# A table and its spilled rows, padded from 46 to 48 rows per half

**Profile.** The page is one execution under the profiler, slowest core; times in us unless marked ns, Lnnn a source line. Parts: engine busy times, 40 slices in busy tenths (PEclk is TensorE's granted clock), DMA queues, the critical chain, the costliest instruction groups (busy, mean ns, idle before and its releaser), DMA issues.

```text
span 1046.3 us, 14096 instructions; the slowest of 8 cores (1035.5 to 1046.3 us)
## 1 busy us (share of the span) xinstructions
PE 905.0 (86%) x4970; PEld 782.2 (75%) x4970; DVE 622.8 (60%) x699; ACT 378.8 (36%) x487; POOL 395.5 (38%) x222
## 2 busy tenths in 40 slices
PE   3662999999899999999999998988978996975875
PEld 2321689998798999999996775856946995965654
DVE  4421755552594415351246678776887666799986
ACT  7501443331213343221354271351550433643443
POOL 3300241221002133330656237264163475765454
PEclk9875769999999999999999998999989998988888
DMA  7354712222501223314651141241333575545552
GB/s 246 113 151 119 239 44 72 65 70 96 161 2 61 84 72 94 82 41 138 208 175 51 33 149 61 81 131 51 101 118 137 154 228 201 197 154 171 165 211 109
DMA packets 44844, 126.54 MB, mean 121 GB/s; under 512 B 12184, under 2 KB 16152, under 8 KB 44392
## 3 DMA queue, kind: packets, MB, share of 16 engines
q1 hardware_dynamic: 35880, 120.86, 35.8%
q10 hardware_dynamic: 8896, 4.78, 1.7%
HBM read 115.80 MB, written 9.83 MB: 120 GB/s over the span
## 4 chain that ended last, share of the span: by engine, by line
PE 50%; DVE 21%; DVEq 7%; DMA 6%; ACT 5%; issue 5%; SPq 4%; POOL 1%; ACTq 1%; POOLq 0%
PE ps L853 14%; PE ps L854 14%; PE ps L855 14%; SPq L597 3%; DVE acc L1677 2%; PE ps L1131 2%; DVE w_lo L493 2%; DMA st_scratch<-st 2%; DVEq L2009 2%; SPq L605 2%; PE ps L942 2%; DVE p_buf L2008 2%; DMA ada<-in_ada_w 1%; DVEq L2171 1%; ACT w_hi L1290 1%
## 5 line engine op out<-in xcount | busy, mean ns | idle before, releaser
L493 POOL TENSOR_TENSOR w_lo<-w_raw,w_hi 128x1024 fp32r<-128x1024 f32 x107 | 276.6, 2594 | 404.7 <-ACT w_hi L1290 400.5
L1290 ACT ACTIVATE w_hi<-w_raw 128x1024 fp32r<-128x1024 f32 x129 | 134.9, 1056 | 91.2 <-PE ps L855 57.3
L853 PE MATMUL ps<-h_hi,w_hi 128*128 128x512 f32 (+4 forms) x344 | 116.2, 338 | 7.2 <-POOL h_lo L844 6.8
L854 PE MATMUL ps<-h_lo,w_hi 128*128 128x512 f32 (+4 forms) x344 | 115.8, 337 | 0.0
L855 PE MATMUL ps<-h_hi,w_lo 128*128 128x512 f32 (+4 forms) x344 | 115.6, 336 | 0.0
L1131 PE MATMUL ps<-p_buf,v_tok 128*128 128x368 f32 (+7 forms) x320 | 79.9, 397 | 26.7 <-DVEq L2084 26.3
L1131 PEld LDWEIGHTS ps<-p_buf,v_tok 128*128 128x128 f32 x320 | 55.7, 200 | 56.8 <-issue 42.2
L853 PE MATMUL ps<-w_hi,h_hi 128*128 128x256 f32 x320 | 91.5, 286 | 0.0
L855 PE MATMUL ps<-w_hi,h_lo 128*128 128x256 f32 x320 | 91.1, 285 | 0.0
L854 PE MATMUL ps<-w_lo,h_hi 128*128 128x256 f32 x320 | 91.1, 285 | 0.0
L853 PE MATMUL ps<-hw,w_hi 128*128 128x368 f32 (+1 forms) x256 | 88.5, 346 | 0.6 <-issue 0.3
(11 more groups left out here) (306 smaller groups left out, 1973.4 us busy)
## 6 DMA issues: line engine op xcount, KB each, us to landing
w_raw<-in_tiles SPq DMA_DIRECT2D x129, 512.0 KB, 4.4
ada<-in_ada_w SPq DMA_DIRECT2D x32, 512.0 KB, 4.3
ada_buf<-in_ada_w SPq DMA_DIRECT2D x16, 512.0 KB, 16.6
x_raw<-in_x_tok SPq DMA_DIRECT2D x8, 512.0 KB, 12.3
hw<-hw_scratch SPq DMA_DIRECT2D x2, 1600.0 KB, 8.0
st_scratch<-st SPq DMA_DIRECT2D x16, 184.0 KB
v_raw<-st_scratch SPq DMA_DIRECT2D x5, 512.0 KB, 7.3
win_raw<-in_win_tok SPq DMA_DIRECT2D x4, 400.0 KB
```

What stands on the lines that cost most here:

```text
L493: return eng.tensor_tensor(w_lo[s][:], w_raw[s][:], w_hi[s][:].bitcast(F32), ALU.subtract).then_inc(w_low[BY_DVE[b]], 1)
L853: pe.matmul(dst, ah, bh, start=start, stop=False)
L854: pe.matmul(dst, ah, bl, start=False, stop=False)
L1290: act.activation(w_hi[SLOT[n]][:], w_raw[SLOT[n]][:], ACT.Copy).then_inc(w_high, 1)
```

**Starting point.**

| | us |
|---|---|
| median of 3 runs | 1049.57 |
| the three runs | 1049.19, 1049.57, 1113.82 |
| span of the profiled execution, slowest core (core 0) | 1046.3 |
| spans of the eight cores in it | 1035.5 to 1046.3 |

**Computes.**

```python
def _fourier_mix(u, fw):
    B, T, _ = u.shape
    ug = u.astype(f32).reshape(B, T, N_GROUPS_B, GROUP_B)
    y = jnp.fft.fft2(ug, axes=(1, 3), norm='ortho').real
    return jnp.einsum('btgc,gcd->btgd', y, fw.astype(f32)).reshape(B, T, D_B)
```

**Modification.** The number of frequencies a half is padded from `WIN_W` = 23 to `DFT_W` = 24, so that a half of the table has 48 columns and the block 96. The two new columns of a half are zeros. The result stands on 96 partitions instead of 92, and each of the 16 spills carries 48 rows instead of 46, the whole of its residue's rows in the scratch tensor. Nothing reads the two further rows.

```diff
-DFT_M = 2 * WIN_W * 2
 C4 = 4
 FG = -(-WIN_W // C4)
+
+DFT_W = FG * C4
+DFT_M = 2 * DFT_W * 2
...
                 for b2 in range(2):
-                    sp.dma_start(rows[2 * i + b2, 0:2 * WIN_W, :], st1[i % 3][b2 * 2 * WIN_W:(b2 + 1) * 2 * WIN_W, :]
+                    sp.dma_start(rows[2 * i + b2], st1[i % 3][b2 * 2 * DFT_W:(b2 + 1) * 2 * DFT_W, :]
                                  ).then_inc(st1_spilled[i % 3], 16)
...
-    tab1 = np.zeros((2, FA, FB // 2, 2, WIN_W, 2))
+    tab1 = np.zeros((2, FA, FB // 2, 2, DFT_W, 2))
...
-            tab1[b2, :, i, b2, :, 0] = np.cos(ang)
-            tab1[b2, :, i, b2, :, 1] = -np.sin(ang)
+            tab1[b2, :, i, b2, 0:WIN_W, 0] = np.cos(ang)
+            tab1[b2, :, i, b2, 0:WIN_W, 1] = -np.sin(ang)
```

**Effect.** Change in run time: -3.7%.

The changed kernel took 1012.06 us (median of four runs, 1003.42 to 1070.04) against 1049.38 for the kernel before (its three runs and a fourth); in the longest of the four, one die ran at a clock of 0.80, and the ratio leaves such runs out. It is 0.9632, with a 95% interval of 0.9567 to 0.9697, or 38.6 us less. Run again later, it was 0.9599 (0.9557 to 0.9641), 42.1 us less. The forecast was 1007, within 998 to 1024.

What follows compares the result with a forecast made beforehand. The start was taken to be bound by spills on two of 16 DMA engines; landing at 51 instead of 93.7 us saves 42.7, padding costs 0.1, so 1049.6 - 42.6 = 1007 us, range 998 to 1024.

Steps and rivals of the forecast that it cites:

- Two engines, then sixteen: Spill transfers: 46 rows run on two DMA engines, 48 on 16, by the largest divisor up to 16.
- The last spill's issue: End of the token blocks: issued at about 42.5 us instead of 70.99, paced by ScalarE's 3.65 us a block.
- The landing: Last spill landed at 51 us instead of 93.7: 6.16 MB at 300 GB/s plus a few us; gain 42.7.
- What comes after: Behind the landing: not shortened; first tile takes 5.83 us to land, modulation's 10.4 us doesn't become the late one.
- The padding itself: Table, products and copy: table adds 0.07 us on the path at the start, copy and products nothing, covered by ScalarE.
- The sum: Whole kernel: -42.7 + 0.1 = -42.6 us on the span of 1046.3, giving 1003.7.
- The slow mix: Rival: spill spread, but reads and spaced row writes run at 200 GB/s, not 300; 1015 to 1021; chance 0.11.
- TensorE did not find its clock: Rival: shorter idleness leaves TensorE at 2.4 GHz, second step up to 9 us less; 998 to 1002; chance 0.10.
- No spreading: Rival: the spill's two engines are fixed, 48 rows go as 46 did, 2.5 us more; 1052; chance 0.04.
- The row pitch of 64 KB: Rival: rows' HBM place limits the spill; 1057 at 53 GB/s; chance 0.02 over 2% slower, 0.02 within.
- The prediction's 5 us more: Within the HBM-place rival: spills take 15 us at 207 GB/s, about 5 more than at 300 GB/s.

Runs made afterwards that it cites:

- the second execution: The changed kernel itself, unaltered, measured again together with two versions that reorder its weight loads: 1008.91 us, ratio 0.9599 to the kernel before.
- the table alone: The changed kernel with its padded table of 96 columns, but each spill carrying 46 of the 48 rows: ratio 1.0001 to the kernel before.
- the rows side by side: The changed kernel with the 48 rows of a transfer adjacent in HBM instead of 64 KB apart: 1010.51 us, ratio 0.9649 to the kernel before.

**Why the prediction was right.**

**Two engines, then sixteen.** Read from the shares 0.13 and 0.63; 48, 47, 46 and 32 with 14 rows all did what the divisor says. The Trainium skill (DMA: Bandwidth & Descriptors, "Why a DMA increments its semaphore by 16 and not by 1") has this rule, and these runs agree: 0.94 of all engines for 48 rows, 0.06 for 47.

**The last spill's issue** was put at 42.5, the pace of ScalarE. It came at 44.37. This term was 2 us too small: ScalarE's sum of 3.65 us a block left out TensorE, which is busy without a gap from 33 to 43 us, since the modulation's products (1.88 us a block) stand between the blocks' own. ScalarE kept its pace, with `x_hi` of block 7 at 35.61 where 36.0 was forecast, but the products of blocks 6 and 7 start 4.23 us apart. A row of the timeline, four of the chain of waits and a window of core 0 of the changed kernel:

```profile
35.61 1.06 ACT L1310 ACTIVATE x_hi<-x_raw 128x1024 fp32r<-128x1024 f32 x1
```
```profile
37.11 0.40 PE ps L855
38.66 0.87 PE ps L919 x8
39.53 1.81 PE ps L878 x4
41.34 0.40 PE ps L855
```
```profile
33.00:43.00 10.00, 10.00 (x45) 5.25 (x45) 8.05 (x11) 6.88 (x12) 4.84 (x2) 1.00 0.92 286
```

**The landing** was put at 51, and came at 51.85 on core 0 (issue of the next load), 52.3 and 53.9 as means of two executions. The mean rate, 300 GB/s in the sum, was 281 from 28 to 50 us, so the 6.16 MB took 21.9 us instead of 20.5. The ceiling had been read too low (the 265 of the earlier trace rows stands at a share of 0.76, and short windows of the changed kernel reach 369 to 393), but the mean is what the sum used. The rest of the way is a tail, for which the sum had only "a few us": the engines do not finish together. In the second execution, on core 5, one engine alone is still at work from 54 to 55 us, at 25 GB/s, and the next load is issued at 55.49.

```profile
28.00:50.00 22.00, 21.41 (x95) 10.58 (x96) 16.33 (x22) 13.88 (x24) 8.12 (x4) 1.00 0.92 281
```
```profile
52.00:53.00 1.00, 1.00 (x3) 0.17 (x2) 0.00 (x0) 0.00 (x0) 0.00 (x0) 1.00 0.35 143
53.00:54.00 1.00, 1.00 (x4) 0.22 (x3) 0.00 (x0) 0.74 (x1) 0.00 (x0) 1.00 0.13 53
54.00:55.00 1.00, 1.00 (x4) 0.20 (x3) 0.58 (x1) 0.82 (x2) 0.00 (x0) 1.00 0.06 25
```

That this step came out within 1 us on core 0 is in part luck: 2.1 us had been added for landing and a late block, and they happened to cover a lower rate and a tail, neither of which had been worked out.

**What comes after** was said not to be shortened, and it held: from the tile's load to the first product it was 7.0 us on the mean of the cores before, 6.9 and 7.0 after, and from there to the projections' weights 15.0, 14.8 and 15.0. On core 0 alone the first stretch looks 2.1 us shorter, 6.4 instead of 8.4, as the first tile lands in 3.75 us and not in 5.83, but its 8.4 was the longest of the eight cores (6.0 to 8.4). The modulation behind the token blocks took TensorE 7.03 us, not 10.4: the 798 ns of the earlier trace rows came from a stretch in part at the lower clock.

**The padding itself** was put at under 0.1 us on the path, and the table alone measured a ratio of 1.0001.

**The sum**, -42.6, stands against -41.1 at the tile's load, -42.3 at the end of the six cores whose clock was whole, -39.5 at both places in the second execution, and -38.6 and -42.1 between the runs.

**The rivals.** The slow mix, 200 GB/s, is out: 281 to 295. TensorE did not find its clock: it is at 0.50 until 74 us, 16 us into the second step, as before until 118, although it stood idle for only 3.8 us ahead of the step instead of 20.6. It was at 1.00 all through the token blocks; what that was worth where the DMA engines, at a share of 0.92 to 0.94, set the landing, no run shows. No spreading is out by the landing. The row pitch of 64 KB is out by the rows side by side: 54.5 against 52.3 and 53.9. The Trainium skill (DMA: Bandwidth & Descriptors, "Latency and other measured facts") has losses from large pitches, small at 512 KiB, where it gives 207 GB/s beside 214 in full, and half the rate at 4 MiB; no run here tried such a pitch. The prediction's 5 us more by that page set its 207 against the 300 GB/s of these traces, and so took for a loss what is hardly one beside the 214.

**What to carry to other kernels.**

Divide the rows of every transfer by 16 before anything else. Where they don't divide, the mean DMA share in a window in which one kind of transfer runs alone, times 16, says how many engines it has. A transfer on few engines is paid for by all that is queued behind it, as each full-width load needs its part from the crowded ones. Pad, or cut into pieces that divide: here neither cost anything that the time could show.

**What the runs showed of the hardware.**

- One engine writes these 4 KB rows at 26 GB/s when the others rest (0.06 of 16, 26 GB/s), two at 53. Sixteen ran at 295 over the stretch of the spills, 18 each, and at 393 in a window behind it in which only loads were under way, 25 each. So a crowded engine is at most half as fast again as its share, which does not help it:

```profile
55.00:57.00 2.00, 0.00 (x0) 0.00 (x0) 0.16 (x1) 1.16 (x2) 0.00 (x0) 1.00 0.99 393
```

- While the spills sit on few engines, about every second issue of SyncE's queue is held: for 6.9 to 7.9 us with one engine, for 3.4 to 4.1 us with two, and once for 7.59. When the spill is spread, its two issues take 0.8 us together. That a full queue of the crowded engine holds the sequencer is my reading of it; no row shows the queue.
- From the last bytes to the issue that waits for them there was about 0.5 us, on every core before, after and with 47 rows. What looked like a longer idle stretch ahead of it was the last one or two engines still at work, at shares of 0.13 and 0.06.
